# 56 V rows of the first tile are gathered one half step earlier

**Profile.** The page is one execution under the profiler, slowest core; times in us unless marked ns, Lnnn a source line. Parts: engine busy times, 40 slices in busy tenths (PEclk is TensorE's granted clock), DMA queues, the critical chain, the costliest instruction groups (busy, mean ns, idle before and its releaser), DMA issues.

```text
span 3889.1 us, 38488 instructions
## 1 busy us (share of the span) xinstructions
PE 2569.1 (66%) x13285; PEld 1592.5 (41%) x13285; DVE 2455.5 (63%) x6129; ACT 580.2 (15%) x1101; POOL 2084.1 (54%) x2206
## 2 busy tenths in 40 slices
PE   4757757858778948977685689786664433234576
PEld 4646755636545606655352356454440100011022
DVE  2368772787875877698679555787396455653201
ACT  1211211111222101322110122221100000000000
POOL 0005432245655465576646655766357677766763
PEclk9878958968989958988796789897885655566677
DMA  4249868669989999998999999999999999999997
GB/s 134 79 144 367 320 215 208 232 252 366 412 319 397 382 367 419 387 405 347 412 398 369 414 402 391 415 365 376 324 373 387 419 420 420 419 412 389 403 419 284
DMA packets 400817, 1357.89 MB, mean 349 GB/s; under 512 B 65968, under 2 KB 69104, under 8 KB 400624
## 3 DMA queue, kind: packets, MB, share of 16 engines
q0 software_dynamic: 313344, 1140.99, 75.7%
q1 hardware_dynamic: 76256, 186.80, 13.3%
q10 hardware_dynamic: 11024, 27.63, 1.9%
HBM read 1341.03 MB, written 13.97 MB: 348 GB/s over the span
## 4 chain that ended last, share of the span: by engine, by line
PE 17%; DMA 14%; POOL 14%; DVE 9%; issue 6%; SPq 1%; ACT 1%; DVEq 0%; ACTq 0%
POOL ring L774 14%; DMA ring<-peer_v,idxT 13%; PE ybank L1463 5%; PE abank L1143 4%; DVE ring L1924 3%; PE abank L1128 3%; DMA ring<-peer_u,idx 1%; PE bbank L1347 1%; PE bbank L1348 1%; SPq L730 1%; DVE arena L1833 1%; DVE arena L1825 1%; DVE arena L1827 1%; PE bbank L1374 1%; DVE arena L1830 1%
## 5 line engine op out<-in xcount | busy, mean ns | idle before, releaser
L1924 DVE CUSTOM_DVE_ANT_0 ring<-ring,xn 128x1024 f32<-128x1024 f32 x1088 | 1295.6, 1218 | 502.7 <-DMA ring<-peer_u,idx 496.9
L774 POOL DMA_INDIRECT ring<-peer_u,idx x1088 | 1035.3, 952 | 986.5 <-DVE gate L1900 276.9
L774 POOL DMA_INDIRECT ring<-peer_v,idxT x1088 | 1040.0, 956 | 769.2 <-PE ybank L1463 295.4
L1463 PE MATMUL ybank<-ring,vst 128*32 128x512 f32 x4352 | 800.5, 827 | 897.5 <-DMA ring<-peer_v,idxT 856.6
L1463 PEld LDWEIGHTS ybank<-ring,vst 128*32 128x32 f32 x4352 | 116.3, 126 | 1355.0 <-issue 1349.3
L1128 PE MATMUL abank<-aT,wring 128*128 128x256 f32 (+1 forms) x2880 | 615.2, 376 | 13.7 <-ACT aT L1051 6.8
L1128 PEld LDWEIGHTS abank<-aT,wring 128*128 128x128 f32 x2880 | 527.2, 202 | 129.4 <-issue 45.3
L1143 PE MATMUL abank<-wring,aT 128*128 128x256 f32 x1152 | 266.8, 392 | 1.0 <-issue 0.7
L1143 PEld LDWEIGHTS abank<-wring,aT 128*128 128x128 f32 x1152 | 223.8, 197 | 54.4 <-issue 23.0
L1143 PE MATMUL abank<-wring,arena 128*128 128x256 f32 (+1 forms) x576 | 159.4, 439 | 31.6 <-DMA wring<-w_pieces 30.2
L1143 PEld LDWEIGHTS abank<-wring,arena 128*128 128x128 f32 (+1 forms) x576 | 123.9, 221 | 83.4 <-issue 58.1
(11 more groups left out here) (282 smaller groups left out, 2807.7 us busy)
## 6 DMA issues: line engine op xcount, KB each, us to landing
wring<-w_pieces SPq DMA_DIRECT2D x350, 512.0 KB, 6.6
ring<-peer_u,idx POOLq DMA_INDIRECT x1088, 8.3
ring<-peer_v,idxT POOLq DMA_INDIRECT x1088, 8.2
xp<-x_prompt ACTq DMA_DIRECT2D x8, 512.0 KB, 6.4
h_rows<-xp ACTq DMA_DIRECT2D x8, 512.0 KB, 7.7
h<-h_rows ACTq DMA_DIRECT2D x8, 512.0 KB, 6.5
out_y_prompt<-h ACTq DMA_DIRECT2D x8, 512.0 KB, 7.4
an<-x_prompt ACTq DMA_DIRECT2D x7, 512.0 KB, 6.9
```

Of the source, the lines that this page charges most:

```text
L774: pool.indirect_dma_start(out=ring[:, r, :], out_offset=None, in_=t["peer_" + kind], in_offset=bass.IndirectOffsetOnAxis(ap=where, axis=0) ...
L1463: last = pe.matmul(YB[g][at_row:at_row + QUAD, :], vst[:, slot, j, :], ring[:, r, 512 * g:512 * g + 512], start=(n // q == 0), stop=(n // ...
L1924: v.tensor_tensor_reduce(out=ring[:, r, :], in0=ring[:, r, :], in1=XN[:], scale=1.0, scalar=0.0, op0=ALU.mult, op1=ALU.add, accum_out=dots ...
```

**Old kernel.**

- time, median of 3: 3871.71 us
- profiled execution, its own time: 3890.85 us
- its span: 3889.1 us
- PE, VectorE busy: 66%, 63% of the span
- software DMA queue (the gathers): 1140.99 MB, 75.7% of 16 engines
- DMA rate over the span: 349 GB/s

**Computes.**

```python
def peer(x, w_q, sub_keys, u_tab, v_tab):       # 16384 experts, rows of 1024 f32
    ...
    def block(xb):                              # 128 tokens
        q = (xb @ w_q).reshape(PEER_TB, PEER_HEADS, 2, PEER_DQ // 2)
        s = jnp.einsum('thcd,cnd->thcn', q, keys32)
        sv, si = lax.top_k(s, PEER_TOPK)
        cand = sv[:, :, 0, :, None] + sv[:, :, 1, None, :]
        cv, ci = lax.top_k(cand.reshape(PEER_TB, PEER_HEADS, PEER_TOPK * PEER_TOPK), PEER_TOPK)
        ...
        e = i1 * N_KEYS + i2                    # 8 heads x 16 picks = 128 experts a token
        gate = jax.nn.softmax(cv, axis=-1)
        a = jnp.einsum('thkd,td->thk', jnp.take(u_tab, e, axis=0), xb)
        wgt = gate * jax.nn.gelu(a, approximate=False)
        return jnp.einsum('thk,thkd->td', wgt, jnp.take(v_tab, e, axis=0))

def layer(h, ...):
    ...                                         # gated DeltaNet and forgetting attention, then w_out
    h = h + peer(rmsnorm(h, norm_ffn), peer_wq, peer_keys, peer_u, peer_v)
    gate = jax.nn.sigmoid(rmsnorm(h, norm_ple) @ w_ple_gate)
    h = h + (p @ w_ple_proj) * gate
```

**Patch.** All V gathers of tile 0 but the last eight are placed in half step 2, two at a time over its slots 4 to 67; before, 64 of them were there and the next 56 in half step 3. The last eight move from slots 0 to 3 of half step 4 to slots 0 to 3 of half step 3. The other tiles keep their places. The order and the numbers in the ring follow from the list, as do the slots in which VectorE prepares the weights.

```diff
--- before.py
+++ after.py
@@ -350,8 +350,8 @@
             else:
                 _placed += spread(_us, range(HEAD, SLOTS))
         _vs = lambda t, a, b: [("v", t, j) for j in range(a, b)]
-        if _s in (2, 3):
-            _placed += spread(_vs(0, 0, 64) if _s == 2 else _vs(0, 64, P - OVER), range(HEAD, SLOTS), 2)
+        if _s == 2:
+            _placed += spread(_vs(0, 0, P - OVER), range(HEAD, SLOTS), 2)
         _t = within(_s - 3)
         if _t:
             _n = rows_of(_t)
@@ -361,8 +361,8 @@
                 _placed += spread(_vs(_t, 0, 28), _front, 2) + spread(_vs(_t, 28, _n - OVER), _back, 2)
             else:
                 _placed += spread(_vs(_t, 0, _n - OVER), range(HEAD, SLOTS), 2)
-        _t = within(_s - 4)
-        if _t is not None and _t != SAMPLE:
+        _t = 0 if _s == 3 else within(_s - 4)
+        if _t is not None and _t != SAMPLE and (_t or _s == 3):
             _placed += spread(_vs(_t, P - OVER, P), range(HEAD), 2)
     for _slot, _e in _placed:
         _step[_slot].append(_e)
```

**Outcome.** Run time stayed within half a per cent, down by 0.26%.

The changed kernel takes 3866.25 us, the median of 15 runs (3852.69 to 3871.07), against 3872.66 us for the kernel before (15 runs, 3859.09 to 3888.01). The ratio is 0.9974, with a 95% interval of 0.9962 to 0.9987: 10 us faster (5 to 15), where 25 were forecast; the two medians alone lie 6 us apart. Run again on another occasion (3873.34 us, 10 runs, against 3879.02 us, 21 runs) it came out at 0.9995 (0.9979 to 1.0011). The first interval leaves out that nothing was gained, the second doesn't: the gain is small, and far from 25 us.

A forecast was written before the change was run, and what follows sets the result against it. The prediction took transfers to bound half step 3 and the plan's own work to set half step 2. Saving 45 us and paying 20 us gave 25 us less, 3847 us, range 3815 to 3878 us.

The forecast's parts named there:

- saving of 45 us in half step 3: Half step 3, 335 us and held by transfers, was to fall to about 290 us, near half step 1's 285 us.
- cost of 20 us in half step 2: Half step 2 was to pay 20 us for 56 more gathers, before the choice of experts, which should hide the rest.
- the allowance for the eight: In half step 3's head, eight incoming V gathers: about 290 us was forecast, against 285 us for half step 1.
- half step 3 was held by its transfers: In half step 3 the DMA engines, 94% busy against 67% in half step 2, were said to set the length.
- the 1.35 us that the prediction put on one: One gather was to take 1.35 us of all DMA engines, computed as 0.757 x 3889.1 / 2176.
- The two sums beside it: For half step 2's 56 added gathers: 76 us of transfers against 78 us idle; 41 us of TensorE's 66 us idle.
- the rest of the kernel keeps its length: From 805 us on, a stream of transfers was to keep its length, so the gain should reach the end.

**Why the prediction was right in its direction and wrong in its size.**

The gain was forecast as 25 us, a saving of 45 us in half step 3 less a cost of 20 us in half step 2. The timed runs gave 10 us (ratio 0.9974, 0.9962 to 0.9987), and a second set 0.9995 (0.9979 to 1.0011), which doesn't exclude that nothing was gained. By the traces, two of each kernel, half step 3 became 25.2 us shorter, half step 2 18.4 us longer and half step 4 3.5 us shorter: 10.3 us in all.

**The main cause: half step 3 had only about 25 us to give, not 45, and half step 2 took 18 of them back.** Measured between instructions of the plan and not between round times, half step 3 took 301.4 and 295.7 us in two traces of the kernel before and 271.8 and 274.9 us in two of the changed one, so 25.2 us less in the mean. With the 56 gathers left out altogether, so that half step 2 paid nothing, the whole kernel took 3854.85 us, 0.9935 of the kernel before (0.9915 to 0.9956): 25 us (17 to 33) is what leaving them out brings. With only the 56 moved, and the last eight left where they were, the kernel took 3879.07 us, 1.0 of the kernel before (0.9987 to 1.0013).

**The step that failed** is the saving of 45 us in half step 3. It took 335 us as the length of half step 3 and 285 us as that of half step 1, the same plan without V gathers, and allowed 5 us for the eight gathers that come into its head. Both lengths were stretches of the clock, cut where a count of gathers looked about right. The stretch up to 1140 us reaches into half step 4, and that from 805 us begins in half step 2. Between the last copy of turned indices of half step 2 (818.9 us) and the next copy of turned weights (1120.3 us) half step 3 was 301 us long, and half step 1 by the same kind of mark 275 us. The comparison itself was sound: without the 56, with 8 V gathers or with none, half step 3 takes what half step 1 takes, 272 to 276 us in five traces (271.8, 274.9, 271.8, 275.9 and 274.2 us). Made at true borders it would have given 301 less 275, 26 us, and with the 20 us charged for half step 2 a gain of 6 us, or of 1 us with the allowance for the eight, which in fact cost nothing there.

**That half step 3 was held by its transfers was right only until it reached that floor.** Its DMA share was 0.96 and 0.97 before and 0.90 and 0.89 after, so about 28 us of all the engines' time are now idle in it, against 10 before, and 46 gathers fewer are issued (140 against 186). The engines' busy time in it fell by 43 us; 25 us of that shortened the half step and 18 us became idle. That is some 0.9 us a gather, so the 1.35 us that the prediction put on one, the queue's share of the whole span divided by all gathers, is too much for one that is moved. The waits for transfers are what went away: in the second trace of the kernel before VectorE waited 24.9 us for U rows and TensorE 29.9 us for V rows, in that of the changed kernel 4.8 and 1.6 us, so there is next to nothing left to take from the transfers. Nor is the floor set by the V gathers: half step 3 with 8 or none of them and half step 1 with none have the same length. What holds it looks like VectorE, which is busy 225 of 275 us with the products of the 128 U gathers and the pair's own work. GpSimd's wait for VectorE to free a buffer in half step 3 goes from 49.5 us before to 116.4 us after, and in half step 1 it is 121.9 us. These are the rows, of the kernel before and the changed one (engine and line, releaser, total us, times, longest):

```profile
POOL ring L774 <- DVE dots L1924: 49.5, 34, 8.0
...
PE ybank L1463 <- DMA ring<-peer_v,idxT: 29.9, 9, 6.7
DVE ring L1924 <- DMA ring<-peer_u,idx: 24.9, 16, 3.8
```

```profile
POOL ring L774 <- DVE dots L1924: 116.4, 71, 10.8
...
DVE ring L1924 <- DMA ring<-peer_u,idx: 4.8, 2, 4.7
...
PE ybank L1463 <- DMA ring<-peer_v,idxT: 1.6, 1, 1.6
```

No run took work off VectorE there, so that part is argued and not shown. In the 50 us in which VectorE is idle it waits mostly for TensorE and ScalarE, so the order in which the three hand work to each other may hold the half step as much as VectorE's own work does; no run tells the two apart.

**The cost of half step 2, 20 us, was right in size.** It measured 18.4 us (255.3 to 273.7 us, two traces each), and 15.1 us (242.8 to 257.9 us) with the sample's state stores moved out of the way in both kernels. Two more traces that have the same half step 2 as one of the kernels, 259.7 us with 64 V gathers and 280.1 us with 120, put it at 19.0 us. The 20 us were a judgement and not worked out, so that they came this near is in part luck. What they rested on was right: the part ahead of VectorE's choice of experts pays (12.9 us with the stores moved, some 16 us without), and the choice hides nearly all, 2.2 us in each pair. The two sums beside it were too high. TensorE's added matmuls of V rows took 31 us (38.8 to 69.9 us in the second traces) and not 41, and the DMA engines became busy for 56 us more and not 76, of some 85 us in which they had been idle: their share rose from 0.67 to 0.83, so on average the transfers don't bound this half step.

**That the rest of the kernel keeps its length was right from half step 5 on.** From the end of half step 4 to its end the kernel took 2436.9 and 2429.9 us before and 2425.0 and 2429.3 us after. But one trace of a kernel says little about 10 us: the profiled spans of the kernel before were 3889.1 and 3868.8 us, those of the changed one 3856.4 and 3868.5 us, and the first pair alone would have shown 33 us.

**The eight last gathers** were charged 5 us in the head of half step 3 and given nothing for leaving half step 4. They cost nothing in the head. Whether half step 4 gains by their leaving isn't settled: with them it took 329.6 us and without them 327.1 us, in the mean of four traces each, with spreads of 5 us.

**What the prediction didn't see** are the sample's state stores in half step 2. With them issued later in both kernels, the kernel before took 3861.36 us and the changed one 3846.6 us, 15 us less, with no run of the one as slow as any of the other. In the kernels as they were the two sets gave 10 and 2 us. Whether the change is truly worth more with the stores moved, and why, is open.

**What to carry to other kernels.**

Measure a stage between two instructions of its own plan, the same in every stage that is compared, and never between round times: here 34 us of the 335 and 10 us of the 285 belonged to the neighbours, and that was the error in the saving. When work leaves a stage that is full of transfers, look for a stage that already runs without that work: its length is the floor, and the saving ends there, however much transfer time was taken away. Before a gain below 1% is explained from one pair of traces, trace both kernels again.

**What the runs showed of the hardware that was not expected.**

A store in pieces of a few bytes can hold up all other transfers. In the second trace of the kernel before, between 644 and 668 us, right after SyncE issued the three stores of the convolution state (line 730), the DMA engines were busy nearly all the time, at a mean of 54 GB/s. Of 1999 packets 1685 were under 512 bytes; those of SyncE's queue had a few bytes each. The columns of the queue rows are packets, MB and the share of 16 engines; the last row is the median time from issue to landing:

```profile
DMA packets 1999, 1.31 MB, mean 54 GB/s; under 512 B 1685, under 2 KB 1685, under 8 KB 1998
...
q0 software_dynamic: 339, 1.27, 75.9%
q1 hardware_dynamic: 1656, 0.01, 24.0%
...
ring<-peer_v,idxT POOLq DMA_INDIRECT x6, 23.0
```

The same stretch of the kernel before with the stores issued later:

```profile
DMA packets 1808, 6.51 MB, mean 271 GB/s; under 512 B 222, under 2 KB 222, under 8 KB 1807
...
ring<-peer_v,idxT POOLq DMA_INDIRECT x6, 8.4
```

In the slow stretch the shares of its four queues add up to 102%, most of it in the 339 packets of the gathers, which moved only 1.27 MB in 24 us: the packets beside the small ones take long too, and a gather lands after 23.0 us. Without the stores it lands after 8.4 us there (the page before has a median of 8.2 us over the whole kernel), and the rate is five times as high. Where the stores were moved to, the slow stretch comes again: from 729 to 765 us of that kernel the mean is 123 GB/s and a gather lands after 15.7 us. Why the large packets take so long beside small ones no run here shows. The Trainium skill, page "DMA: Bandwidth & Descriptors", section "Queues, rings and completion order", says that each DMA engine goes round robin between the queues it has work for, one packet (there a bundle of several descriptors) at a time; two queues that are slow together in this trace agree with that. The same page gives in its "Specifications" 512 bytes as the least size for full rate, and the 54 GB/s here, against 381 GB/s in half step 3 of the same trace, agree.

SyncE was also taken up by issuing alone: the state store of 256 KB held its queue for 24.6 us in one trace of the kernel before and 12.2 us in the other, and 26.1 and 29.6 us in two of the changed kernel. The next weights were issued only when it was through. The Trainium skill, page "Trainium Kernel Development and Optimization", section "Key Constraints", says that transfers issued by several engines run on the same 16 DMA engines and that what is saved by issuing from more than one is the issue time. This trace agrees in the first part: the gathers, issued by GpSimd, slowed while SyncE's small packets ran. The moved stores took both burdens from that stretch, the small packets and the time to issue them, and no run separates the two: together they gave 0.9979 of the kernel before (0.9967 to 0.9991) without the change, and 0.9936 (0.9919 to 0.9954) with it.
